# Encoder layer on eight cores: two products a block for the dt projection in place of three

**Profile.** How to read it: one execution, slowest core, us unless ns; L and a number is a source line. 1 busy time by engine, 2 the same in 40 slices (tenths; PEclk the granted TensorE clock), 3 DMA queues, 4 the chain that set the end, 5 groups by cost and what they waited for, 6 DMA issues and landing times.

```text
span 812.8 us, 14061 instructions; the slowest of 8 cores (805.1 to 812.8 us)
## 1 busy us (share of the span) xinstructions
PE 788.6 (97%) x5739; PEld 770.0 (95%) x5739; DVE 400.5 (49%) x850; ACT 252.6 (31%) x452; POOL 144.2 (18%) x240
## 2 busy tenths in 40 slices
PE   6999899999999999999999999999999999999995
PEld 5999899999999999999999997988999999999995
DVE  1433752275978787878723212254611255553124
ACT  1332333266332323232322402542600232331032
POOL 0000201012333333242201330032000022220000
PEclk7999999999999999999999868999999999999998
DMA  8997762011010101010175413555588599977762
GB/s 267 336 319 224 241 206 73 27 52 53 27 53 27 52 28 53 27 50 30 42 209 191 146 62 122 164 164 173 182 252 262 157 313 311 322 257 258 243 195 83
DMA packets 35488, 127.03 MB, mean 156 GB/s; under 512 B 4192, under 2 KB 5344, under 8 KB 34528
## 3 DMA queue, kind: packets, MB, share of 16 engines
q1 hardware_dynamic: 34848, 124.36, 48.0%
q10 hardware_dynamic: 576, 1.77, 0.9%
HBM read 122.98 MB, written 3.13 MB: 155 GB/s over the span
## 4 chain that ended last, share of the span: by engine, by line
PE 88%; DVE 4%; DMA 3%; ACT 3%; issue 1%; DVEq 0%; SPq 0%; ACTq 0%
PE PS L585 47%; PE PS L560 27%; DMA w_raw<-in_w 3%; PE PS L681 3%; PE PS L672 2%; PE PS L605 1%; DVE xp L1252 1%; DVE conv L1219 1%; PE PS L767 1%; PE PS L803 1%; PE PS L748 1%; PE PS L598 1%; ACT p_hi L851 1%; PE PS L749 1%; DVE p_lo L1258 1%
## 5 line engine op out<-in xcount | busy, mean ns | idle before, releaser
L585 PEld LDWEIGHTS PS<-nf,w_raw 128*128 128x128 f32 x1280 | 174.7, 197 | 8.3 <-issue 3.7
L585 PE MATMUL PS<-nf,w_raw 128*128 128x148 f32 (+2 forms) x1280 | 179.0, 301 | 3.6 <-ACT sg L880 2.5
L560 PE MATMUL PS<-p_hi,w_hi 128*128 128x348 f32 x504 | 111.4, 329 | 2.5 <-ACT pre L957 2.5
L560 PE MATMUL PS<-p_hi,w_lo 128*128 128x348 f32 x504 | 107.9, 322 | 0.0
L560 PE MATMUL PS<-p_lo,w_hi 128*128 128x348 f32 x504 | 107.6, 322 | 0.0
L585 PE MATMUL PS<-gh,w_raw 128*128 128x148 f32 x832 | 106.4, 289 | 1.1 <-DMA w_raw<-in_w 1.1
L585 PEld LDWEIGHTS PS<-gh,w_raw 128*128 128x128 f32 x832 | 105.3, 190 | 1.4 <-DVE fb L1320 1.3
L1084 POOL COPY pre<-tab 128x3 f32<-128x3 f32 x24 | 73.3, 3057 | 174.2 <-DVE conv L1219 127.9
L1219 DVE SCALAR_TENSOR_TENSOR conv<-pre,tab,conv 128x522 f32<-128x522 f32 (+1 forms) x132 | 86.9, 720 | 6.7 <-ACT conv L959 5.7
L560 PEld LDWEIGHTS PS<-p_hi,w_hi 128*128 128x128 f32 x504 | 84.4, 190 | 2.8 <-ACT pre L957 2.7
L560 PEld LDWEIGHTS PS<-p_lo,w_hi 128*128 128x128 f32 x504 | 85.4, 189 | 0.0
(11 more groups left out here) (240 smaller groups left out, 881.7 us busy)
## 6 DMA issues: line engine op xcount, KB each, us to landing
w_raw<-in_w SPq DMA_DIRECT2D x213, 512.0 KB, 4.7
xp<-in_xp SPq DMA_DIRECT2D x4, 1044.0 KB, 12.6
w_raw<-in_w SPq DMA_DIRECT2D x8, 384.0 KB, 4.2
h_str<-in_hs ACTq DMA_DIRECT2D x1, 1024.0 KB, 7.7
w_raw<-in_w SPq DMA_DIRECT2D x8, 128.0 KB, 2.2
out_ssm<-h_str SPq DMA_DIRECT2D x1, 1024.0 KB, 9.8
out_ssm<-h_win SPq DMA_DIRECT2D x1, 1024.0 KB, 14.7
h_res<-in_xw SPq DMA_DIRECT2D x2, 352.0 KB, 4.8
```

Of the source, the lines that this page charges most:

```text
L560: last = pe.matmul(slot_p(n)[:, c, :], w, chunk(t, k, W, c * WC, (c + 1) * WC), start=k == 0 and z == 0, stop=k == KD - 1 and z == 2)
L585: last = pe.matmul(slot(n), w_raw[q % NR][:, kk * P:(kk + 1) * P], operand(n, k), start=k == 0, stop=k == nk_all - 1)
```

**Timings so far.**

- median of 3 runs: 838.64 us (812.65 to 840.54)
- the profiled execution: 814.61 us
- its slowest core, span: 812.8 us
- PE busy: 788.6 us, 97%
- DVE, ACT, POOL busy: 400.5, 252.6, 144.2 us
- chain that ended last: PE 88%, of it the three lines of prefix products (L560) 27% of the span
- L560, products: x504 for each of the three pairs; 111.4, 107.9 and 107.6 us busy

**Task.**

```python
n = rmsnorm(h, L['g_mix'])
xbc, new_mconv = causal_dwconv(proj(OFF_XBC, OFF_DT), st_mconv, L['ssm_conv_w'], L['ssm_conv_b'])
xbc = jax.nn.silu(xbc)
...
dt = jax.nn.softplus(proj(OFF_DT, OFF_CF).astype(jnp.float32) + L['ssm_dt_bias'].astype(jnp.float32))
a = -jnp.exp(L['ssm_a_log'].astype(jnp.float32))
ys, new_ssm = ssd_scan(xs, dt, a, bm, cm, st_ssm)
```

**Modification.** The weight tile of dt holds its 32 columns twice, then zeros. Of the first copy the rounded half is kept, and the second is overwritten with its remainder, so that one stationary block has both halves side by side. The tile w_lo of this unit holds the rounded half and zeros behind it, and the unit multiplies the first block by p_hi and the second by p_lo: two products a block. The result has 64 rows in place of 32; they are evicted together, and in the step dt_tok nine products with a constant that has two ones in each column take the place of nine transposes.

```diff
@@ -555,10 +555,11 @@
                     if n == U_PRE:
                         pe.wait_ge(S("p_lo_" + p_lo_engine(k)), P_LO_COUNT[k])
                     wh, wl = w_hi[i % NH][:, k * P:(k + 1) * P], w_lo[q % NR][:, k * P:(k + 1) * P]
-                    for z, (w, t) in enumerate(((wh, p_hi), (wh, p_lo), (wl, p_hi))):
+                    pairs = ((wh, p_hi), (wl, p_lo)) if n == U_DT else ((wh, p_hi), (wh, p_lo), (wl, p_hi))
+                    for z, (w, t) in enumerate(pairs):
                         for c in range(3):
                             last = pe.matmul(slot_p(n)[:, c, :], w, chunk(t, k, W, c * WC, (c + 1) * WC),
-                                             start=k == 0 and z == 0, stop=k == KD - 1 and z == 2)
+                                             start=k == 0 and z == 0, stop=k == KD - 1 and z == len(pairs) - 1)
                 if part == 1:
                     last.then_inc(S("tile_mm"), 1)
 
@@ -643,8 +644,8 @@
                     pe.wait_ge(S("dt_raw"), 1)
                     pe.wait_ge(S("bt_evac"), 1)
                     for b, c0 in enumerate(DT_BLOCKS):
-                        last = pe.transpose(PS[:, 6, b * HEADS:(b + 1) * HEADS], dt_t[0:HEADS, c0:c0 + P],
-                                            cst[0:HEADS, CST["ident"]:CST["ident"] + HEADS])
+                        last = pe.matmul(PS[:, 6, b * HEADS:(b + 1) * HEADS], dt_t[0:2 * HEADS, c0:c0 + P], c_("pair", HEADS, 2 * HEADS),
+                                         start=True, stop=True)
                     last.then_inc(S("dt_tok_ps"), 1)
                 elif kind == "dt_dec":
 
@@ -912,7 +913,7 @@
                 elif kind == "dt_raw":
 
                     wait_unit(act, U_DT)
-                    src, r_ = slot_p(U_DT, HEADS), slice(0, HEADS)
+                    src, r_ = slot_p(U_DT, 2 * HEADS), slice(0, 2 * HEADS)
                     bias = tab[r_, TAB["dt_bias"]:TAB["dt_bias"] + 1]
                     A_(dt_t[r_, 0:TS], src[:, 0, 0:TS], ACT.Identity, bias=bias)
                     A_(dt_t[r_, TS:M], src[:, 2, WC - NM:WC], ACT.Identity, bias=bias)
@@ -1263,7 +1264,16 @@
                     i, q = n - U_PRE, FIRST_TILE[n]
                     ve.wait_ge(S("w_hi"), i + 1)
                     ve.wait_ge(S(f"w_in{q % NR}"), 16 * (q // NR + 1))
-                    TT(w_lo[q % NR][:, :], w_raw[q % NR][:, :], w_hi[i % NH][:, :].bitcast(F32), ALU.subtract).then_inc(S("w_lo"), 1)
+                    if n == U_DT:
+
+                        hi, lo = by_head(w_hi[i % NH][:, :], KD), by_head(w_lo[q % NR][:, :], KD)
+                        raw = by_head(w_raw[q % NR][:, :], KD)
+                        own.do(TT(hi[:, :, HEADS:2 * HEADS], raw[:, :, HEADS:2 * HEADS], hi[:, :, HEADS:2 * HEADS].bitcast(F32), ALU.subtract))
+                        nc.vector.tensor_copy(lo[:, :, 0:HEADS], hi[:, :, 0:HEADS].bitcast(F32))
+                        nc.vector.tensor_copy(lo[:, :, HEADS:2 * HEADS], hi[:, :, 2 * HEADS:3 * HEADS].bitcast(F32))
+                        nc.vector.tensor_copy(lo[:, :, 2 * HEADS:P], hi[:, :, 2 * HEADS:P].bitcast(F32)).then_inc(S("w_lo"), 1)
+                    else:
+                        TT(w_lo[q % NR][:, :], w_raw[q % NR][:, :], w_hi[i % NH][:, :].bitcast(F32), ALU.subtract).then_inc(S("w_lo"), 1)
                 elif kind == "E" and evac_engine(arg[0]) == "dve":
 
                     n, = arg
@@ -1538,6 +1548,10 @@
         kind, m = UNITS[n][:2]
         w, c0 = (w_in, cols[kind]) if kind in cols else (W[other[kind][0]], other[kind][1])
         part = w[k0 * P:(k0 + nk) * P, c0 + m * P:c0 + (m + 1) * P]
+        if kind == "dt":
+
+            dt = part[:, :HEADS]
+            part = np.concatenate([dt, dt, np.zeros((len(dt), P - 2 * HEADS), np.float32)], 1)
         out[q, :, :nk * P] = part.reshape(nk, P, P).transpose(1, 0, 2).reshape(P, nk * P)
     return out
 
@@ -1570,6 +1584,7 @@
     c[:, CST["ident"]:CST["ident"] + P] = k == s
     c[:, CST["tri"]:CST["tri"] + P] = k <= s
     c[:, CST["aft"]:CST["aft"] + P] = k > s
+    c[:, CST["pair"]:CST["pair"] + HEADS] = k % HEADS == s[:, :HEADS]
     k, s = k[:SM], s[:, :SM]
     same = (k < TS) == (s < TS)
     c[:SM, CST["tri0"]:CST["tri0"] + SM] = (k <= s) & same
```

More of the change, by code:

```diff
@@ L71 @@
 CST = {"ident": 0, "tri": P, "aft": 2 * P, "tri0": 3 * P, "aft0": 3 * P + SM, "msk": 3 * P + 2 * SM,
-       "mskx": 3 * P + 2 * SM + 2}
-NCST = CST["mskx"] + 2 * P
+       "mskx": 3 * P + 2 * SM + 2, "pair": 3 * P + 2 * SM + 2 + 2 * P}
+NCST = CST["pair"] + HEADS
 OST = {"cf": 0, "sc": KD * 2 * (CK - 1), "xbc": KD * 2 * (CK - 1) + KD * 4, "ff": KD * 2 * (CK - 1) + KD * 4 + 24 * 6}
```

**After the run.** Change in run time: +0.39%.

The kernel became slower: the ratio of its time to that of the kernel before is 1.0039, 95% interval 1.0023 to 1.0055. Of 815.8 us, the median of nine runs of the kernel before, that is 3.2 us. The nine runs of each kernel spread over 812.65 to 841.5 us before and 816.38 to 843.02 us after.

What follows compares the result with a forecast made beforehand. TensorE was taken as the bound: 3.8 us saved, 1.3 left after a wait, less a possible 1.6 for the clock and 0 to 0.5 for plain products, in the mean about 0.3 us faster: 838.3 us, range 810.5 to 841.5.

Steps and rivals of the forecast that it cites:

- The saving on dt's products: In dt's unit: dropping 24 of 72 products at 0.159 us each takes 3.8 us off TensorE's own path.
- The wait that takes most of it back: Before B's first transposes, after dt's unit: TensorE waits some 2.4 us for B's SiLU, leaving 1.3 of 3.8 us.
- The fall of the clock behind that wait: Behind TensorE's new wait for B's SiLU: granted clock 0.53 for 3.4 us, losing 1.6 us; six chances in ten.
- The token step: Turning dt to tokens: nine products shaped like the nine transposes (0.74 us), twice the rows; as plain products 0 to 0.5 us more.
- strongest way to slower: Clock falls for longer than 3.4 us and plain products cost 0.5 us: together about 2 us, so 840.6 us.

**Why the prediction missed the direction.**

**What the change cost.** The kernel became 0.39% slower, 3.2 us of about 816, because the step that turns dt to tokens went from nine transposes to nine plain float32 products. That cost 1.46 us directly and 1.5 us more through the clock behind it, 3.0 us on seven of eight cores. With the transposes put back and all else of the change kept (which leaves the remaining weight half out of dt), the kernel took 0.9988 of the time before (0.9954 to 1.0022). With only these nine products put into the kernel before, the stretch around them grew by 1.45 us on four cores and by 3.0 on the other four. Of the 3.8 us of products saved, a new wait left 1.4 and a first fall of the clock behind it took 1.5; with the 3.0 us this makes 3.2 us from B 0's eviction to B 1's on most cores. The later units of the prefix stage add some 0.6 us, without a known cause.

**The saving on dt's products: right.** The prediction took 24 products at 0.159 us, 3.8 us, as TensorE's own path. With the two products a block kept, the transposes back in the token step and B 0's transposes moved to the middle of unit B 1, the stretch from B 0's eviction to B 1's took 21.90 us in place of 24.55 on all cores, with a new wait of 1.10 us in it: 3.8 us had gone.

**The wait that takes most of it back: right.** The prediction saw that TensorE would arrive ahead of the SiLU of B 0, wait some 2.4 us, and keep 1.3 us. It waited 2.23 us, and measured from B 0's eviction the transposes came 1.44 us earlier.

**The fall of the clock behind that wait: right, as a chance of six in ten.** The loss was put at 1.6 us from a stretch of the profile before in which the clock had fallen behind an idle time of 2.5 us. It was 1.53 us and came on seven of eight cores. The same fall showed on four and on eight cores in two traces of the kernel that kept this wait and had the transposes in the token step. With the wait filled with products that nothing reads it came on no core, and the stretch became 1.53 us shorter. This agrees with what the Trainium skill says in TensorE: Matmul & The Clock Gate, under "HAM oscillation — how this bites in real kernels": waits between bursts of products bring the half rate back, and the next burst starts slow. The waits of the page's example are longer, some 3 to 5 us; here one of 2.23 us was enough on 19 of 24 cores. With this fall and without the plain products the stretch would have been even with before, at +0.2 us. The other cores of the trace before already showed it as a matter of chance: a wait of 2.45 us near 100 us stands in all eight, and over the 4.8 us behind it the granted clock was 0.64 on six of them and 1.00 on two, one of these the slowest core, whose rows the prediction read. Cores 0 and 1 behind that wait:

```profile
100.58:105.38 4.80, 4.80 (x25) 4.80 (x26) 4.66 (x7) 1.25 (x2) 0.00 (x0) 0.64 0.21 82
101.62:106.42 4.80, 4.48 (x32) 4.12 (x32) 4.66 (x7) 1.25 (x2) 0.00 (x0) 1.00 0.47 173
```

**The token step: this step failed.** The prediction said that nine products "have the shape of the nine transposes", 0.74 us, "as plain products 0 to 0.5 us more". They took 2.19 us, 1.46 us more, where the sum had 0 to 0.5 without a row for it. A transpose of float32 data is one entry in the trace, a plain float32 product two (the products of the prefix stage, whose operands are stored as fp32r, are one entry each, x72 for the 72 of a unit), and with 32 columns each entry took about twice as long from start to start (0.12 us in place of 0.06). The trace of before showed the doubling in an earlier stage. One unit of eight float32 products there, on the timeline:

```profile
96.89 2.28 PE L585 MATMUL PS<-nf,w_raw 128*128 128x148 f32 x16 [0.43 <-DVE ya_op L1285]
```

Eight products are x16, while the seven transposes of B 0 are x7 in that trace and the nine of the token step x9. The Trainium skill, in Perfetto Trace Analysis under "Transposes", has the rule: "Ensure logical transpose operations use transpose, as opposed to a standard matmul." This case agrees, with 2.19 against 0.74 us. The change wanted the sum of two rows, which a transpose doesn't give, but what that sum cost was 3.0 us, against 1.3 to 1.4 that the whole saving left.

**A fall of the clock without a wait: not in the prediction.** It looked for the fall only behind idle time. Between the token step and the products around it there is none, and the clock still fell on 7 of 8 cores. Over the four kernels with plain products in this step it was 19 of 32 cores (7 in the changed kernel, 4 with only these products put into the kernel before, 5 with B 0's transposes moved, 3 with the wait filled), and over four traces with the transposes in it none of 32. The prediction's strongest way to slower, 2 us, had a longer fall and 0.5 us for the products. The 3.2 us measured lie beyond it because there were two falls and the products cost 1.46 us. The sum also left a term out at its ends: 1.3 us kept, less 1.6 for the clock and 0.5 for the products, is 0.8 us slower and not 0.5, and with six chances in ten for the fall the mean is some 0.1 us faster and not 0.3. Neither changes the outcome.

**What stays open.** The kernel with the transposes back and those of B 0 moved was 5.6 us faster than the kernel before (4.0 to 7.3 by the interval). Of this 2.65 us are seen in the stretch, and 0.6 are lost again behind it; where the others come from was not tested. It leaves the remaining weight half out of dt. The complete kernel with only B 0's transposes moved was read in that stretch alone, with 23.4 to 26.4 us against 24.55 before. Also not tested is why the fall is missing on single cores.

**What to carry to other kernels.**

A saving of products is worth what the next wait leaves of it, and then what the clock leaves of that: here 3.8 us became 1.4 through the wait and nothing through the clock. With the step that waited placed later and the transposes back in the token step, the same two products a block gave a kernel 0.69% faster, but one that leaves the remaining half of dt's weights out; whether a complete kernel gains by them is not shown. Count the entries of the trace (x16 for eight products, x9 for nine transposes) before an operation is priced by its shape, and read the clock behind stretches of narrow products as well as behind waits.

**What the runs showed of the hardware that was not expected.**

- Plain float32 products of 32 columns: 18 entries in 2.19 us for nine products, the same for 32 and for 64 rows; nine transposes of the same data 0.74 us.
- The granted clock fell to half rate behind these 2.19 us with no idle time around them, on 19 of 32 cores, for 1.5 us on all but two of these. Behind 0.93 us of transposes, a wait of 1.10 us and 0.71 us of transposes it fell on none of eight. With plain products (2.16 us) in place of the second transposes, behind the same wait, it fell on five of eight, and on two of these, where it fell already within the products, the loss was 3.1 us, two falls' worth.
- A wait of 2.23 to 2.45 us did not bring the fall on every core: behind 2.23 us it came on 19 of 24, behind the 2.45 us near 100 us in the kernel before on six of eight.
- With two products a block for dt (the changed kernel, and those with the transposes put back, with and without B 0's transposes moved), each of the later x units took 13.80 to 13.83 us from eviction to eviction, in place of 13.78 to 13.79 before: 0.03 us each, and some 0.6 us from B 1 to the end of the prefix stage. Nothing in the traces says why. With the plain products alone put into the kernel before it was 13.78 to 13.79.
